# Two-layer encoder trunk: the first expert retrieval split by token group, with attention steps moved into it

## What was changed

The first retrieval is computed for the own tokens first (64 tokens x 2 head groups on the partitions, 4 rounds of 16 rows) and then for the halo tokens in the same way; the number of rows stays 128. The running sum starts with the residual in `acc` (`begin_acc`), and the normed tokens are written to both halves of the partitions in `mid` (`twin_mid`). A row's product now has a 128 x 64 weight, one for each column half. Between the halo rows 88 to 127 stand the attention's steps that need own tokens alone: projection, rotation, norm, own scores. In the second retrieval all four queries come ahead, v has 14 buffers (8 of them in the buffers of the output projection's weights) and is gathered 12 rows behind u. The key and value weights are loaded whole with the first queries' weights. Cut to its core:

```diff
-U_RING, V_RING, DIAGS = 8, 6, 8
-ARENA = 18504
-ROUNDS = [PH, PH // 2]
+U_RING, V_RING, DIAGS = 8, 6, 16
+V_RINGS = [V_RING, V_RING + 8]
+ARENA = 18848
+GROUP = PH // 2
+ROUNDS = [2 * GROUP, GROUP]
 PIECE = TOPK // 2
 WEIGHED = TOPK // 4
-AHEAD = 2
+AHEAD = [2, 4]
+BEHIND = [4, 12]
+OWN_ROWS = GROUP * TOPK
...
+        def v_row(layer, g):
+            at = g % V_RINGS[layer]
+            if at < V_RING:
+                return v_rows[at]
+            at -= V_RING
+            return direct_place((D_WO, D_WO + 1)[at // 4])[0][:, D * (at % 4):D * (at % 4 + 1)]
+        def v_before(layer, g):
+            at = g % V_RINGS[layer]
+            return -(-(ROUNDS[0] * TOPK - at) // V_RING) if layer and at < V_RING else 0
+        def stage(layer, r):
+            return r // GROUP if layer == 0 else 2
+        def rms(layer, r):
+            return 3 + stage(layer, r)
+        def scores_at(layer, r):
+            return [pb[6], pb[7], accs[1], pb[4]][r] if layer else pb[6 + r % 2]
...
+            attention_constants()
+            sp.wait_ge(sem("q_mm"), PH)
+            sp.wait_ge(sem("row_added0"), TOPK * PH - 6)
+            for i in (D_WO, D_WO + 1, D_Q1, D_Q1 + 1, D_Q1 + 3, D_Q1 + 2):
+                dst, loaded, _n = direct_place(i)
+                if i == D_Q1 + 3:
+                    sp.wait_ge(sem("q_proj"), 2)
+                elif i == D_Q1 + 2:
+                    sp.wait_ge(sem("kv_mm"), 4)
+                sp.dma_start(dst[:, :], stream[NSPLIT + i]).then_inc(loaded, 16)
...
+                behind = BEHIND[layer]
+                for at in range(TOPK * rounds + behind):
+                    if layer == 0 and at == OWN_ROWS:
+                        rotation_tables()
                     if at < TOPK * rounds:
                         gather_u(at // TOPK, at % TOPK)
-                    if at >= WEIGHED:
-                        gather_v((at - WEIGHED) // TOPK, (at - WEIGHED) % TOPK)
+                    if at >= behind:
+                        gather_v((at - behind) // TOPK, (at - behind) % TOPK)
...
+            def own_attention(g):
+                if g == 91:
+                    dve.wait_ge(sem("row_added0"), OWN_ROWS)
+                    dve.wait_ge(sem("q_rows_tr"), PH)
+                    nc.vector.tensor_copy(x1c, accs[0]).then_inc(sem("x1_own"), 1)
+                elif g == 99:
+                    folded_transposed("x1o", 2, 0)
...
+                n, b = PH * layer + r, r % 2
+                bank, i = pb[4 + b], (D_Q1 + r if layer else D_Q0 + r % GROUP)
+                wait_direct(i)
+                w = direct(i, 512)
+                if n >= 2:
+                    pe.wait_ge(sem("q_ready"), n - 1)
+                for k in range(KT):
+                    if n == 0 and k % 4 == 0:
+                        pe.wait_ge(sem("x0_T"), k // 4 + 1)
+                    if layer == 0:
+                        x_ = xT.rearrange("p (k t) -> p k t", k=KT)[:, k, OWN * (r // GROUP):OWN * (r // GROUP) + OWN]
+                    else:
+                        x_ = x1T[:, 0, k % 4, k // 4, :]
+                    for z in range(2):
+                        mm = nc.tensor.matmul(bank[OWN * z:OWN * z + OWN, 0:256], x_, w[:, k, 256 * z:256 * z + 256],
+                                              start=k == 0, stop=k == KT - 1)
+                mm.then_inc(sem("q_mm"), 1)
+                pe.wait_ge(sem("q_rows"), n + 1)
+                    mm = nc.tensor.transpose(bank[:, 256 + P * s:256 + P * s + P], q_rows[b][:, P * s:P * s + P], ident[:, :])
+                mm.then_inc(sem("q_rows_tr"), 1)
+                pe.wait_ge(sem("q_ready"), n + 1)
+                if n >= 2:
+                    pe.wait_ge(sem("score_used"), n - 1 if layer == 0 else PH)
+                dst = scores_at(layer, r)
+                for s in range(2):
+                    mm = nc.tensor.matmul(dst[:, P * s:P * s + P], q_T[:, b, P * s:P * s + P], keysT[:, layer, s, :],
+                mm.then_inc(sem("score_mm"), 1)
...
+            def begin_acc():
+                for g in range(2):
+                    for half in range(2):
+                        rows_, at = slice(OWN * g, OWN * g + OWN), slice(OWN * half, OWN * half + OWN)
+                        nc.tensor.matmul(accs[g][at, :], ident[rows_, rows_], xres[rows_, 512 * half:512 * half + 512],
+                                         start=True, stop=False).then_inc(sem("acc_begun"), 1)
+            def twin_mid(g):
+                rows_ = slice(OWN * g, OWN * g + OWN)
+                for half in range(2):
+                    nc.tensor.matmul(mids[half], twin[rows_, :], xres[rows_, 512 * half:512 * half + 512],
+                                     start=True, stop=True).then_inc(sem("mid_ready"), 1)
...
+                    if layer == 0 and g == OWN_ROWS - 2:
+                        pe.wait_ge(sem("dot_done0"), OWN_ROWS)
+                        twin_mid(1)
+                    ring = V_RINGS[layer]
                     pe.wait_ge(sem("diag_ready" + n), g + 1)
-                    pe.wait_ge(sem(f"v_loaded{g % V_RING}"), 16 * (before + g // V_RING + 1))
+                    pe.wait_ge(sem(f"v_loaded{g % ring}"), 16 * (v_before(layer, g) + g // ring + 1))
+                    acc_ = accs[stage(layer, g // TOPK) % 2]
                     for half in range(2):
-                        at = slice(OWN * half, OWN * half + OWN)
-                        dst, weights = (accs[half], diag[g % DIAGS][:, :]) if layer == 0 else \
-                            (accs[0][at, :], diag[g % DIAGS][:, 0:OWN])
-                        mm = nc.tensor.matmul(dst, weights, v_rows[g % V_RING][:, 512 * half:512 * half + 512],
-                                              start=g == 0, stop=g == last)
-                        if g == last and (half or layer == 0):
-                            mm.then_inc(sem("peer_out" + n), 1)
-                    if g < last:
-                        mm.then_inc(sem("row_added" + n), 1)
+                        mm = nc.tensor.matmul(acc_[OWN * half:OWN * half + OWN, :], diag[g % DIAGS],
+                                              v_row(layer, g)[:, 512 * half:512 * half + 512],
+                                              start=layer == 1 and g == 0, stop=g in (OWN_ROWS - 1, last))
+                    mm.then_inc(sem("row_added" + n if g < last else "peer_out" + n), 1)
+                    if layer == 0:
+                        own_attention(g)
...
+                if g == 88:
+                    folded_transposed("x1_own", x1c, "x1o")
+                    pe.wait_ge(sem("ss_ready"), 2)
+                    nc.tensor.matmul(pb[5][:, 0:1], twin[:, :], ss[:, 6:7], start=True, stop=True).then_inc(sem("ss_twin"), 1)
+                elif g in (94, 96):
+                    h = (g - 94) // 2
+                    if h == 0:
+                        pe.wait_ge(sem("x1o_T"), 1)
+                        for i in range(2):
+                            wait_direct(D_Q + i)
+                    else:
+                        pe.wait_ge(sem("attn_root"), 1)
+                            mm = nc.tensor.matmul(pb[4 + h][OWN * z:OWN * z + OWN, 0:256], x_[:, k % 4, k // 4, :],
+                elif g == 98:
+                    wait_direct(D_KV)
+                    keys_or_values(accs[0][0:OWN, 0:256], x_, kv)
+                elif g == 100:
+                    keys_or_values(accs[0][0:OWN, 256:512], x_, kv, KT)
...
+            def attention():
+                x_, kv = x1T[:, 1, :, :, :], direct(D_KV, 256)
+                folded_transposed("x1_halo", x1h, "x1h")
+                pe.wait_ge(sem("ss_ready"), 3)
+                nc.tensor.matmul(pb[5][:, 256:257], twin[:, :], ss[:, 7:8], start=True, stop=True).then_inc(sem("ss_twin"), 1)
+                pe.wait_ge(sem("x1h_T"), 1)
+                for k in range(KT):
+                    for z in range(2):
+                        mm = nc.tensor.matmul(pb[6][OWN * z:OWN * z + OWN, 0:2 * HD], x_[:, k % 4, k // 4, :],
+                                              kv[:, k, 2 * HD * z:2 * HD * z + 2 * HD], start=k == 0, stop=k == KT - 1)
+                mm.then_inc(sem("kv_mm"), 1)
+                keys_or_values(accs[1][OWN:P, 0:256], x_, kv, KT)
+
+                pe.wait_ge(sem("turned"), 2)
+                nc.tensor.transpose(pb[5][:, 0:P], halo_turned, ident[:, :]).then_inc(sem("k_tr"), 1)
+                pe.wait_ge(sem("k_T"), 2)
+                scored(1).then_inc(sem("qk_mm"), 1)
```

More of the change, by code:

```diff
@@ L156, in build @@
         best = a.take(P).rearrange("p (r k) -> p r k", r=PH)
+        sink = a.take(SLOTS)
+        head_ss, head_rt, head_rs = a.take(12), a.take(12), a.take(12)
+        halo_ss, halo_rt, halo_rs = a.take(2), a.take(2), a.take(2)
+        smax, nmax, ssum, esink, srec = (a.take(8) for _ in range(5))
+        qkg = a.take(2 * HD).rearrange("p (s d) -> p s d", s=2)
+        rope_t = a.take(2 * HD).rearrange("p (s d) -> p s d", s=4)
+        rope_h = a.take(HD).rearrange("p (s d) -> p s d", s=2)
```

(163 more changed lines are left out.)

408 lines of the change are left out of this document (175 added, 233 removed).

## The computation

```python
def peer_layer(h, w_query, keys_1, keys_2, expert_u, expert_v):      # 8 heads, top 16 of each
    q = (xt @ w_query).reshape(B * S, PEER_HEADS, 2, PEER_HALF)
    s1 = einsum('thd,nd->thn', q[:, :, 0], keys_1); s2 = einsum('thd,nd->thn', q[:, :, 1], keys_2)
    ...                                          # top 16 of s1 and of s2, then top 16 of their sums
    a = gelu(einsum('td,thkd->thk', xc, expert_u[ic])) * gate
    return einsum('thk,thkd->td', a, expert_v[ic])

for i in range(2):
    h = rmsnorm(x, mix_norm_g[i])
    x = x + (chunk_gmlp(h, ...) if i == 0 else window_sink_attention(h, ...))
    x = x + peer_layer(rmsnorm(x, ffn_norm_g[i]), ...)
```

## The kernel as it stood

| What | Value |
|---|---|
| time, median of 3 runs | 889.04 us |
| the profiled execution's own time | 881.69 us |
| span of its slowest core | 879.9 us |
| spans of the 8 cores | 862.7 to 879.9 us |
| PE / DVE / ACT / POOL busy | 70% / 56% / 25% / 48% |
| moved by DMA | 270.78 MB, mean 308 GB/s |
| mean granted TensorE clock, median of the dies | 0.855 and 0.831 |

### Its profile

How to read it: one execution, slowest core, us unless ns; L and a number is a source line. 1 busy time by engine, 2 the same in 40 slices (tenths; PEclk the granted TensorE clock), 3 DMA queues, 4 the chain that set the end, 5 groups by cost and what they waited for, 6 DMA issues and landing times.

```text
span 879.9 us, 7924 instructions; the slowest of 8 cores (862.7 to 879.9 us)
## 1 busy us (share of the span) xinstructions
PE 615.1 (70%) x2732; PEld 290.9 (33%) x2732; DVE 493.8 (56%) x1102; ACT 219.3 (25%) x448; POOL 421.2 (48%) x446
## 2 busy tenths in 40 slices
PE   4899999945764777775777676658984656444665
PEld 2457965621331432423324222223642012100111
DVE  4777899545536284461845647343525745637443
ACT  4756944210212012120121212102322021201111
POOL 6112740064645656366664565644007565555661
PEclk9999989979777888988888788999996558655567
DMA  9999979999989989899899999997958999999996
GB/s 270 333 337 338 328 200 310 319 306 323 307 275 302 300 291 329 299 311 355 281 326 303 332 323 330 334 335 261 360 226 254 328 316 333 314 315 316 330 328 233
DMA packets 62175, 270.78 MB, mean 308 GB/s; under 512 B 7250, under 2 KB 7506, under 8 KB 58168
## 3 DMA queue, kind: packets, MB, share of 16 engines
q0 software_dynamic: 55952, 203.02, 70.4%
q1 hardware_dynamic: 6184, 67.26, 23.1%
HBM read 269.73 MB, written 0.26 MB: 307 GB/s over the span
## 4 chain that ended last, share of the span: by engine, by line
DMA 24%; PE 21%; DVE 17%; another core or an unknown queue 17%; issue 8%; POOL 7%; ACT 4%; SPq 1%; DVEq 0%; POOLq 0%; ACTq 0%
DMA arena<-in_v_table,arena 17%; PE acc L1191 7%; DVE arena L852 7%; DMA arena<-in_u_table,arena 4%; POOL arena L413 4%; PE acc L1080 4%; DMA raw<-in_stream 3%; POOL arena L421 3%; PE mid L1015 2%; DVE wsp L655 1%; PE bank L1029 1%; PE bank L1047 1%; ACT arena L593 1%; PE bank L1146 1%
## 5 line engine op out<-in xcount | busy, mean ns | idle before, releaser
L1191 PE MATMUL acc<-arena 128*128 128x512 f32 (+1 forms) x768 | 375.5, 765 | 194.6 <-issue 78.3
L852 DVE SCALAR_TENSOR_TENSOR arena<-arena,mid 128x1024 f32<-128x1024 f32 x192 | 229.1, 1218 | 178.2 <-DMA arena<-in_u_table,arena 114.7
L421 POOL DMA_INDIRECT arena<-in_v_table,arena x192 | 181.5, 946 | 200.1 <-PE acc L1191 110.3
L1191 PEld LDWEIGHTS acc<-arena 128*128 128x128 f32 (+1 forms) x768 | 125.2, 206 | 438.8 <-issue 375.7
L413 POOL DMA_INDIRECT arena<-in_u_table,arena x192 | 182.0, 948 | 170.1 <-DVE arena L823 98.9
L583 ACT ACTIVATE arena<-arena 128x4 f32<-128x4 f32 x48 | 9.9, 206 | 371.6 <-DVE arena L852 252.3
L655 DVE TENSOR_TENSOR wsp<-raw,wsp 128x2048 bf16<-128x2048 f32 x36 | 87.1, 2452 | 18.4 <-ACT wsp L454 18.4
L454 ACT CAST wsp<-raw 128x2048 bf16<-128x2048 f32 x34 | 62.9, 1900 | 35.3 <-PE bank L1033 15.0
L862 DVE SCALAR_TENSOR_TENSOR arena<-arena,routing 128x4 f32<-128x4 f32 x48 | 10.7, 223 | 93.3 <-ACT arena L583 82.0
L593 ACT ACTIVATE arena<-ident,arena 128x128 f32<-128x128 f32 x128 | 40.8, 389 | 7.9 <-DVE arena L862 6.7
L1015 PE MATMUL mid<-wsp,arena 128*128 128x512 bf16 x144 | 35.4, 400 | 6.1 <-DVE wsp L655 2.4
(11 more groups left out here) (229 smaller groups left out, 537.4 us busy)
## 6 DMA issues: line engine op xcount, KB each, us to landing
raw<-in_stream SPq DMA_DIRECT2D x25, 2048.0 KB, 18.1
wsp<-in_stream SPq DMA_DIRECT2D x4, 2048.0 KB, 17.5
arena<-in_u_table,arena POOLq DMA_INDIRECT x192
arena<-in_v_table,arena POOLq DMA_INDIRECT x192
raw<-in_stream SPq DMA_DIRECT2D x4, 512.0 KB, 10.3
wsp<-in_stream SPq DMA_DIRECT2D x2, 1024.0 KB, 12.2
xres<-in_x_main SPq DMA_DIRECT2D x1, 512.0 KB, 5.8
arena<-in_mix_main POOLq DMA_DIRECT2D x1, 512.0 KB, 14.2
```

The costliest lines, as they stand in the source:

```text
L421: pool.indirect_dma_start(v_rows[g % V_RING], None, v_tables[layer], bass.IndirectOffsetOnAxis(ap=expert[:, r, k:k + 1], axis=0)) \
L852: nc.vector.scalar_tensor_tensor(u_rows[g % U_RING], u_rows[g % U_RING], 1.0, mid[:, :], ALU.mult, ALU.mult, accum_out=dots[:, r, k:k + 1] ...
L1191: mm = nc.tensor.matmul(dst, weights, v_rows[g % V_RING][:, 512 * half:512 * half + 512], start=g == 0, stop=g == last)
```

## On the chip

Run time went up by 4.5%.

The changed kernel takes 929.64 us (median of 4 runs, 925.59 to 933.43) against 889.41 us: a ratio of 1.0452, 95% interval 1.0375 to 1.0528. It is slower by 40 us. The profiled execution took 925.59 us and its slowest core 923.9 us; the cores' granted TensorE clock fell to 0.711 and 0.696 (medians of the dies).

A forecast was written before the change was run, and what follows sets the result against it. Gathers (DMA) were taken to bound the kernel almost everywhere; gains of 12 us (attention), 4 (end), 6 (second retrieval's rate) and 4 (first retrieval), against 8 lost, made about 18 us less: 871 us, range 850 to 892.

The forecast's parts named there:

- the streamed weights of about 12.6 MB still have to land, which at 314 GB/s is 40 us of the 57: Attention, 604 to 661 us: landing the streamed weights takes 40 us, so the gain can't be much more than 12 us.
- 12 us less was counted: Attention: query projection moved among halo rows, fewer last rows, half the keys' projection, query rotation and residual add gone: 12 us.
- A loss of 4 us was counted: First retrieval: 4 us gained by side-by-side products; 8 us lost to projection bursts, switching `mid` and a longer start.
- A gain of 6 us in its rate: Second retrieval: DMA rate rises from 308 to about 318 GB/s on 219 us, 6 us gained.
- 4 us at its end: End of second retrieval: one row instead of five remains after the last v, with v 12 rows behind: 4 us gained.
- The clock: First retrieval: granted clock probably falls from 0.86 towards 0.61, so a row gets little shorter: 4 us gained.
- The strongest way to the other side: First retrieval: at low clock, projections between rows hold up v's ring of six; 25 us longer, time 896 us.

## Review

### Why the prediction was wrong

The prediction was 871 us, range 850 to 892, with 0.11 on slower by over 2%; measured were 929.64 us, 40 us above the kernel before. The retrievals are made of rows: of each row one gather from the u table and one from the v table, a dot product on VectorE, and a product on TensorE that adds the v row to a sum. x2 is the result of attention, which stands between the two retrievals.

**The main cause** is that the change releases 10 MB of streamed weights at the moment at which the last v gathers of the first retrieval are issued. The stream and the gathers share the 16 DMA engines, the gathers got 23.7% of their time from 618 to 644 us, and the last row was added 32.3 us after the last dot product where it had been 10.2 us. With that release alone put back (after 126 and not 122 of the 128 rows) the kernel took 903.63 us: 26 of the 40 us came back, the 32.3 us became 10.0, and no later stage became longer. The Trainium skill states both halves of this on its page "DMA: Bandwidth & Descriptors": that transfers run on the same 16 engines and interleave whoever issued them ("Issuing engines are not separate DMA queues"), and that an engine takes turns between queues packet by packet ("Queues, rings and completion order"). The trace agrees with the first: the shares of the two queues from 618 to 644 us, 76.9% and 23.7%, fill the 16 engines. It fits the second from 622 to 630 us, where 145 packets of the stream passed beside 153 of the gathers, at 14.7 KB and 3.9 KB each, though it does not show the turns of a single engine. After 630 us the gathers passed 80 packets beside 329, which turns alone don't explain.

**The step that failed: "the streamed weights of about 12.6 MB still have to land, which at 314 GB/s is 40 us of the 57".** It took the weights for a floor under attention that stays where it is, and put what an earlier release costs at nothing; it cost the 22.1 us between the last dot product and the last row. In the kernel before, the attention's constants, which waited for the last dot product, stood ahead of the weights in the issue order and kept them off the last gathers. The change moved the constants ahead and lowered the row number, and the weights left from under attention: on the slowest core DMA was 98% busy in the 44 us before attention's own chain and 14% busy in the 44 us of it. The converse trial, the lower row number in the kernel before, took 884.97 us against 886.66, because the constants still went first there; the earlier release is harmful only when it really comes ahead of the gathers.

**The attention chain: right in direction, mis-sized.** 12 us less was counted, the last rows included. From the last row to x2 the chain went from 35.8 to 30.1 us. It ran at a lower clock, 0.81 on the slowest core where it had been 0.97, behind 44 us with TensorE about half idle at 0.54; its output projection took 8.39 us instead of 7.10. With the release put back the chain was 27.2 us, 8.6 less than before, at a clock of 0.91.

**The first retrieval: the sign of the net was right, its size not.** A loss of 4 us was counted; the last dot product came 17.2 us later. Measured from the first dot product, the rows are 10 us behind by row 16 (58.7 against 48.4 us), still 9 us behind at row 72 and 14 us behind at the end; the first dot product itself came 4 us later (187.0 against 183.0). So the start costs the most; some 5 us come behind row 72, where the projections stand between halo rows, but no trial takes them apart. The switch of the multiplied tokens to the halo cost 10 us more at row 64, and they were given back by row 72. With the second query ahead of the normed tokens the first row came 5 us earlier, and the last dot product 0.5 us; the median time of that kernel was 13 us lower, 916.9 us, which its profile, of its longest execution (923.22 us), doesn't explain. What makes the start late is not settled. Part of it goes with a late copy: on four cores of one die the second query's copy on ScalarE came 9.2 to 11.2 us after the recorded end of its product, and row 16's dot product 59.8 to 67.1 us after the first one; on the other four it came after 51.2 to 57.6 us, and in the kernel before after 46.6 to 51.1.

**The second retrieval: wrong.** A gain of 6 us in its rate and 4 us at its end was counted; it became 6.1 us longer. DMA moved 300 GB/s there on the slowest core, not the 318 counted on and not the 308 of before. The last row indeed follows the last v after 1.09 us instead of 6.15, but with v gathered 12 rows behind u, 12 gathers stand between the last dot product and the last row: that takes 17.5 to 22.2 us by core, median 18.5, where it was 7.5. The last dot product comes 5 us sooner after the first gather (200.1 against 205.4), which gives back only a part. With v 4 rows behind this stretch was 219.0 us, with 12 behind 219.4, so the lag itself neither gains nor loses. Four queries ahead belong to the 12 rows: with two ahead the stretch was 233.1 us.

**The clock: right that it falls, and that rows hold up v's buffers.** It fell from 0.855 and 0.831 to 0.711 and 0.696 (medians of the two dies), and GpSimd waited 73.5 us for rows instead of 63.1. The strongest way to the other side was sought there, with the first retrieval 25 us longer and 896 us; it did grow by 17.2 us, but no trial shows how much of that is the clock's. The larger loss came from the weights, which the prediction had not put among the rivals.

Of the 40 us the best trial, with the release put back, the second query ahead and v 4 rows behind, leaves 11: 895.75 us, ratio 1.0127. The traces place 13.6 us: 14.8 us in the first retrieval and 5.7 in the second, less 6.9 us from the shorter attention chain.

### What to carry to other kernels

When transfers are moved earlier, ask which late, small transfers they will meet: a bulk load issued beside the last gather took 77% of the engines here, and all that waits for that gather pays. Before a wait is relaxed, read in the timeline of the issues which wait really holds the transfer: the row number in the kernel before held it for 0.7 us at most, the constants ahead of it for 5 us. And a buffer or an order that is sized for a lag (two or four queries ahead, four or 12 rows behind) can't be judged apart from that lag.

### What the runs showed that was not expected

While both queues had work, the bulk stream and the gathers passed packets at nearly equal counts, 145 and 153 in 8 us, so that the larger packets, 14.7 KB against 3.9 KB, took 71.8% of the engines. A second thing stays unexplained: at the start of both retrievals, while gathers fill the DMA engines, a query's copy on ScalarE started up to 15 us after the recorded end of the product that it waits for. On the changed kernel's slowest core (timeline):

```profile
183.48 5.72 PE L1239 MATMUL bank<-raw,arena 128*64 128x256 f32 x32
...
199.73 0.37 ACT L583 COPY arena<-bank 128x256 f32<-128x256 f32 x1 [31.97 <-remote]
...
200.16 0.69 PE L1244 MATMUL bank<-ident,arena 128*128 128x128 f32 x2 [10.96 <-ACT arena L583]
```

The product's records end at 189.2 us, and the copy starts at 199.73. In every profile of the changed kernel and of its trials it hit the second query of the first retrieval, by 6.7 to 14.8 us, on the four cores of one die, and no core of the other; in the kernel before, the copies of one die's cores were late by up to 7.0 us. Which die it was differed between profiles; no run here tells its cause.
